# Other byte offsets for the split weight panels of a two-block network on one core

### Which function is being tuned?

```python
def swiglu(h, w_gate, w_up, w_down):
    return (jax.nn.silu(h @ w_gate) * (h @ w_up)) @ w_down

def peer_ffn(n, w_q, sub_keys, expert_u, expert_v):      # 16384 experts, 16 chosen per head
    ...
    act = jax.nn.gelu(jnp.einsum("thkd,td->thk", u, xt))
    return jnp.einsum("thk,thkd->td", (gate * act).astype(v.dtype), v)

for layer in range(DEPTH_2):
    x = x + 0.5 * swiglu(rms_norm_2(x, ffn1_norm[layer]), ...)
    ...
    x = x + mix
    x = x + 0.5 * swiglu(rms_norm_2(x, ffn2_norm[layer]), ...)
```

### What does the change do?

Three unused pieces of SBUF, of 384, 64 and 64 bytes per partition, are placed ahead of the high weights, between the high and the low weights, and behind the low weights. The high weights then begin at 0 and the low weights at 64 modulo 512 bytes. The pieces add up to 512 bytes, so that everything allocated after them keeps its offset modulo 512. No instruction, size or order changes.

```diff
+WEIGHT_GAPS = (96, 16, 16)
...
         self.n_hi = self.tensor("normed_high", DC, T, dt=FR)
         self.n_lo = self.tensor("normed_low", DC, T, dt=FR)
         self.ring = self.tensor("weight_ring", SLOTS, PANEL)
+        self.high_gap = self.tensor("weight_high_gap", WEIGHT_GAPS[0])
         self.w_hi = self.tensor("weight_high", PARTS, PANEL, dt=FR)
+        self.low_gap = self.tensor("weight_low_gap", WEIGHT_GAPS[1])
         self.w_lo = self.tensor("weight_low", PARTS, PANEL, dt=FR)
 
+        self.tensor("squares_gap", WEIGHT_GAPS[2])
         self.sum = self.tensor("residual_squares", T)
         self.square = self.tensor("square", 2, T)
```

### What did one profiled run look like?

How to read it: one execution, slowest core, us unless ns; L and a number is a source line. 1 busy time by engine, 2 the same in 40 slices (tenths; PEclk the granted TensorE clock), 3 DMA queues, 4 the chain that set the end, 5 groups by cost and what they waited for, 6 DMA issues and landing times. The chain is left out here.

```text
span 3780.7 us, 50559 instructions
## 1 busy us (share of the span) xinstructions
PE 3597.0 (95%) x17260; PEld 3066.2 (81%) x17260; DVE 2138.2 (57%) x3425; ACT 1499.7 (40%) x2624; POOL 1916.7 (51%) x1466
## 2 busy tenths in 40 slices
PE   7988999899999989999999998999999999899999
PEld 5746899898999989998887765788778887567887
DVE  4875599885799977665333536433343332554330
ACT  2342455674333324354332444443234432444432
POOL 0453477345777867755544432454445544024454
PEclk9999999999999999999999998999999999799999
DMA  4202345466999979942233211223222233012233
GB/s 181 73 17 84 102 163 169 157 222 247 376 385 381 402 295 341 345 173 96 95 94 104 84 56 39 92 97 94 89 86 98 94 94 128 12 37 92 97 93 93
DMA packets 170409, 565.13 MB, mean 149 GB/s; under 512 B 15122, under 2 KB 55186, under 8 KB 152757
## 3 DMA queue, kind: packets, MB, share of 16 engines
q1 hardware_dynamic: 151860, 429.52, 33.8%
q0 software_dynamic: 18432, 134.23, 8.9%
HBM read 516.23 MB, written 47.45 MB: 149 GB/s over the span
## 5 line engine op out<-in xcount | busy, mean ns | idle before, releaser
L278 POOL TENSOR_TENSOR weight_low<-weight_ring,weight_high 128x512 fp32r<-128x512 f32 x1264 | 1726.0, 1387 | 1720.9 <-ACT weight_high L250 1396.5
L292 PE MATMUL banks<-normed_high,weight_high 128*128 128x512 f32 (+1 forms) x2528 | 952.9, 377 | 29.2 <-DVE normed_low L882 8.6
L293 PE MATMUL banks<-normed_low,weight_high 128*128 128x512 f32 (+1 forms) x2528 | 942.0, 373 | 0.0
L250 ACT ACTIVATE weight_high<-weight_ring 128x512 fp32r<-128x512 f32 x632 | 398.6, 631 | 1308.7 <-PE banks L299 1252.2
L299 PE MATMUL banks<-normed_high,weight_low 128*128 128x512 f32 (+1 forms) x2528 | 573.7, 368 | 5.6 <-POOL weight_low L278 5.3
L292 PEld LDWEIGHTS banks<-normed_high,weight_high 128*128 128x128 f32 x2528 | 485.4, 192 | 99.6 <-issue 26.0
L293 PEld LDWEIGHTS banks<-normed_low,weight_high 128*128 128x128 f32 x2528 | 485.1, 192 | 62.0 <-issue 2.6
L299 PEld LDWEIGHTS banks<-normed_high,weight_low 128*128 128x128 f32 x2528 | 462.9, 188 | 67.8 <-POOL weight_low L278 8.8
L252 ACT ACTIVATE weight_high<-weight_ring 128x512 fp32r<-128x512 f32 (+1 forms) x632 | 389.6, 617 | 90.2 <-PE banks L299 79.8
L2051 DVE TENSOR_TENSOR square<-square,banks 128x512 f32<-128x512 f32 x88 | 60.4, 687 | 410.0 <-PE banks L299 408.4
L292 PE MATMUL banks<-parked_high,weight_high 128*128 128x384 f32 x768 | 260.3, 339 | 20.1 <-DVE parked_low L1593 13.7
(11 more groups left out here) (373 smaller groups left out, 5624.2 us busy)
## 6 DMA issues: line engine op xcount, KB each, us to landing
weight_ring<-in_experts SPq DMA_DIRECT2D x256, 512.0 KB, 6.8
weight_ring<-in_ffn_gate SPq DMA_DIRECT2D x88, 512.0 KB, 3.7
weight_ring<-in_ffn_up SPq DMA_DIRECT2D x88, 512.0 KB, 3.7
weight_ring<-in_ffn_down SPq DMA_DIRECT2D x64, 512.0 KB, 3.5
expert_gates<-spread_space SPq DMA_DIRECT2D x6, 4096.0 KB, 13.2
parked_space<-expert_gates SPq DMA_DIRECT2D x24, 768.0 KB, 10.0
parked_space<-parked_activations SPq DMA_DIRECT2D x20, 768.0 KB, 12.4
weight_ring<-in_a_w_in SPq DMA_DIRECT2D x28, 512.0 KB, 3.7
```

Of the source, the lines that this page charges most:

```text
L250: m.nc.scalar.activation(m.w_hi[:, s % PARTS, 0:HALF], m.ring[:, s, 0:HALF], ACT.Copy).then_inc(m.half_high, 1)
L278: m.nc.gpsimd.tensor_tensor(m.w_lo[:, s % PARTS, at], m.ring[:, s, at], m.w_hi[:, s % PARTS, at].bitcast(FP), ALU.subtract).then_inc(done, 1)
L292: m.nc.tensor.matmul(out, w_hi, hi(c), start=(first and c == 0), stop=False)
L293: m.nc.tensor.matmul(out, w_hi, lo(c), start=False, stop=False)
```

### How fast was the old version?

| what | value |
|---|---|
| time, median of 3 runs | 3785.9 us (3785.13 to 3787.29) |
| the profiled execution: its own time | 3782.49 us |
| the profiled execution: span from first to last instruction | 3780.7 us |
| TensorE matmul busy (PE) | 3597.0 us, 95% of the span |
| TensorE weight load busy (PEld, overlaps PE) | 3066.2 us, 81% |
| VectorE / ScalarE / GpSimd busy | 57% / 40% / 51% |
| mean granted TensorE clock | 0.970 of full speed |
| GpSimd's idle time ahead of the low subtractions, to ScalarE's high half | 1396.5 us |
| TensorE's waits at the low products for GpSimd | 5.3 us in all |

### Did it help?

Change in run time: +0.83%.

The changed kernel takes 3821.22 us (median of 3 runs, 3811.86 to 3823.26) against 3785.9 us, 35 us more by the medians. The ratio over the runs is 1.0083, with a 95% interval of 1.006 to 1.0106, so the kernel is about 0.8 to 0.9% slower. The profiled execution took 3823.26 us with a span of 3821.4 us. The instructions are the same, 50559, and so is the granted clock, 0.971 beside 0.970. The lines of the changed kernel's source lie four further down: L292, L293, L299 of before are L296, L297, L303 of after.

The account below looks back on a forecast made before the run. TensorE's stream of weight matmuls was taken to set the time. A quarter of 13 ns per start over 7584 matmuls, about 25 us of a 100 us ceiling, off 3786 us gave 3760 us; range 3690 to 3800 us.

Parts of the forecast that it names:

- The place: All weight matmuls: TensorE's stream sets the time; only the 13 ns per start beyond 512 columns' 213 ns can move.
- the direction: SwiGLU weight loads and activation streams, both at offset 128, may meet in memory; moving weights to 0 or 64 shortens starts.
- a quarter of the 13 ns: 512-column matmuls: estimated part of each start's cost beyond its columns that goes, gaining about 25 us.
- The rival on the other side: New offsets make loads and streams, or GpSimd's reads, meet: 3 ns more per matmul, about 3810 us; slower had chance 0.18.
- the sum: 1504, 576 and 448 high-part matmuls of 512 columns stand for 7584 in all; at 13 ns about 100 us, the ceiling.
- The dense expert stage: Dense expert stage: DMA engines 98% busy at 373 GB/s, so a shorter matmul gains little there; no us given.

### Why was the prediction wrong?

It forecast 3760 us within 3690 to 3800 us, and the kernel took 3821 us, 35 us or about 0.9% more than before by the medians.

**The place was right.** The prediction said that TensorE's stream of weight matmuls sets the time and that only the distance between their starts can move. So it was: with the same instructions, the mean distance from the start of a 512-column matmul to the next start was 226.7 to 226.9 ns before and 230.7 to 234.3 ns after, and GpSimd's idle time did not shrink (1720.9 us before, 1754.6 us after).

**The failed step was the direction.** The prediction said that the load of the next weights and the stream of activations might meet in the memory because both begin at the same byte offset modulo 512, and that setting them apart would take off a quarter of the 13 ns a start costs beyond its columns. It named this a guess, yet built its number on it. The runs show the reverse: equal offsets were already the shortest distance seen, and the change made it longer. With weights and activations both at 0 and the ring that the weights arrive in left at 128, the distances were 226.7 to 226.9 ns again; with the weights 64 bytes above the activations they were 232.6 to 234.1 ns and the kernel 1.29% slower; with 256 bytes between them they were as before and the ratio 0.9997. The 13 ns did not shrink in any of the seven layouts tried besides the one before.

**The main cause of the measured outcome** is therefore the offset of the weights against the activations: 128 bytes below for the high weights (the rounded part of each panel), 64 for the low ones (the remainder). It adds 3.8, 7.4 and 4.1 ns to the distances of the three matmuls that each of 2880 chunks (128 rows of weights, 512 columns of activations) takes, 44 us; the profiled executions differ by 41 us. With the weights put back at the activations' offset, both at 0, nothing of it was left. The high weights are enough for all of it: moved alone, they cost 43 us (ratio 1.012); the low weights moved alone cost 15 us (1.0038). The two do not add up, and why is not shown; the runs do show that a shifted part also lengthens distances of matmuls on the other part (low products at an offset of zero took 229.8 ns behind shifted high weights).

**The rival on the other side was nearly right, and too small.** The prediction's strongest slower case was 3 ns more for each of 7584 matmuls, 3810 us, if loads and streams, or GpSimd's reads, met where they had not met before. It was a mean of 5.1 ns for 8640 matmuls of 512 columns, as the last SwiGLU network's 1056 were left out of the sum. Of its two causes the runs fit the first, loads against streams, and not GpSimd's reads: with the ring and the high weights, which GpSimd reads, left as the change has them and the activations moved along, the loss was gone. The case deserved more than 0.18, and its own 3810 us lay outside the stated range.

**The dense expert stage** was said to gain little from a shorter matmul, since its DMA engines are 98% busy. The other direction shows the same: its 384-column matmuls stand 2 to 3 ns further apart on the high weights, and the stage took no longer (422 us after, 428 us before, in one trace each). The long distances between its matmuls, waits for the most part, took up the difference: 20.0 us after and 30.0 us before. That they fell by more than was added is not explained: at unchanged distances the stage took 415 to 435 us in other kernels. So the loss is that of the 512-column matmuls.

**What stays open** is what inside the memory or TensorE makes the distance depend on the offset. No run separates the weight loads' reads from the activations' reads. The weight load's own row tells nothing: its median is 188 ns in the kernels before and after alike. Other engines are not it: in the trace of the changed kernel, the mean distance behind products of high weights and high activations is 230.7 ns where GpSimd is busy in its middle and 230.9 ns where it is idle, and 230.5 and 230.9 ns for ScalarE.

The Trainium skill, page "SBUF — State Buffer", section "Who interferes with whom", says that TensorE reads moving operand and weights through two independent ports, and that TensorE and ScalarE never wait on anyone. The trace agrees that GpSimd and ScalarE do not slow it, by the distances just named. But the mean distance of 226.9 ns that becomes 234.3 ns by the weights' addresses alone, and is 226.9 ns again when the activations follow, shows that with two ports the distance still depends on how the two addresses lie to each other; here the measurement decides. Whether one read waits for the other no run shows.

### What carries over to other kernels?

When TensorE's matmuls stand back to back, compare the distance between starts over all panels before and after any change of the SBUF layout, even one of a few unused bytes: here weights 64 or 128 bytes off cost 0.4 to 1.3%. Let the weights begin at the activations' offset modulo 512, or 256 bytes from it, where this kernel lost nothing, and pad small tensors allocated ahead of them so that this stays so. Count the loss where TensorE sets the time: in the stage whose DMA engines were 98% busy, longer distances did not make the stage longer. A guess on which layout is better, with no row at another layout, should be priced alike in both directions.

### What did the runs show of the hardware that was not expected?

- The distance between starts is steady to 1 ns at equal offsets (226 or 227 ns for 96% of the 512-column matmuls before), and takes values from 224 to 241 ns in the changed kernel. It repeats by the place in the panel: in the kernel with the low weights moved alone, the low products go 229, 232, 226, 229, 232, 226 ns.
- Longer distances go on behind the matmuls on the shifted weights: for about four products on the high weights behind the low products (the kernel with low weights moved alone, 235.0, 228.4, 232.0 and 230.5 ns and then 227 ns), and through the eight low products behind shifted high weights (229.8 ns in the mean). At 384 columns the low products hardly pay themselves: 173.2 ns in the changed kernel and 173.9 ns with the low weights moved alone, 173.6 ns before.
- With the residual, the activations, the weights and everything behind them moved by 384 bytes modulo 512 (the activations and weights from 128 to 0) and the ring left at 128, the dense expert stage, its DMA engines 99% busy, ran at 387 GB/s instead of 373, and the kernel 0.44% faster than before. In that stage packets of 1024 bytes took 48 ns in the mean instead of 51, and packets of 1536 bytes 66 instead of 70; over the whole trace these were 48.8 and 65.3 ns, against 50.3 to 50.9 and 68.0 to 68.2 ns in the seven other kernels. Which tensor's place does it was not tried.
